# Own weight blocks and recurrence levels laid between the thirds of the prefix projections, in one stretch of the program

### Which function is being tuned?

```python
def mixer_layer(x, pos, mem_k, mem_v, s0, attend, lb, g_norm, w_in, g_q, w_uq, g_kv, g_ho, w_branch, w_out):
    h = rmsnorm(x, g_norm)
    z = jnp.einsum('btd,de->bte', h, w_in)
    (cq, ckv_raw, kr, z_a, f_raw, qb_raw, i_raw, z_b, qc_raw, z_c, g_raw) = jnp.split(z, ...)
    ...
    o_a = attend(q_nope, q_pe, ckv, k_pe)
    f = lb + (1.0 - lb) * jax.nn.sigmoid(f_raw.astype(jnp.float32))
    o_b, s_new = hgrn2_recurrence(jax.nn.silu(qb_raw).reshape(hk), (1.0 - f).reshape(hk),
                                  jnp.log(f).reshape(hk), i_raw.reshape(b, t, B_HEADS, B_VDIM), s0)
    o_b = rmsnorm(o_b, g_ho).reshape(b, t, BRANCH_WIDTH)
    o_c = cross_attn(qc_raw, mem_k, mem_v)
    o = jnp.stack([o_a * jax.nn.silu(z_a), o_b * jax.nn.silu(z_b), o_c * jax.nn.silu(z_c)], axis=2)
    proj = jnp.einsum('btne,ned->btnd', o, w_branch)
    gate = jax.nn.sigmoid(g_raw.astype(jnp.float32)).reshape(b, t, N_BRANCH, D_MODEL).astype(x.dtype)
    y = jnp.einsum('btd,de->bte', jnp.sum(gate * proj, axis=2), w_out)
    return x + y, ckv, k_pe, s_new.astype(x.dtype)
```

### What was edited?

The own blocks that came in a block of the program of their own are put between the thirds of the prefix projections. The heads' decay blocks come first, then the rotary block, then the two latent blocks. Of the 59 blocks (the 3 latent query blocks are now split as the others are) 35 stand behind the 24 thirds of the 8 decay blocks, one or two behind each; 12 more, with the 8 levels, stand among the rotary and latent projections. The memory blocks come after them, and 4 merge gate blocks last. The high and the low part of the prefix weights have one buffer each (6 before); the raw ones have 2 (3 before). Own weights have a ring of 3 buffers and 3 pairs of parts (5 and 4 before), in a place that at first holds the raw value weights. The eviction of a group of two blocks becomes one of each block. The boundary between the two blocks of the program is gone.

```diff
 ALL_BLOCKS = 4 + KVC + 1 + HB
-GROUPS = [("latent query", 3)] + [("recurrence query", 2)] * 4 + [("memory query", 2)] * 2
-GROUPS += [("memory key", 2)] * 2 + [("memory value", 2)] * 2
-GROUPS += [("branch gate", 2)] * 6 + [("merge gate", 2)] * 12
-LEAD = GROUPS[0][1]
+GROUPS = [("latent query", 2), ("latent query", 1)] + [("recurrence query", 2)] * 4 + [("memory query", 2)] * 2
+GROUPS += [("branch gate", 2)] * 6 + [("merge gate", 2)] * 4
+EARLY_GROUPS = len(GROUPS)
+GROUPS += [("merge gate", 2)] * 6 + [("memory key", 2)] * 2 + [("memory value", 2)] * 2 + [("merge gate", 2)] * 2
 FIRST = [sum(n for _, n in GROUPS[:i]) for i in range(len(GROUPS) + 1)]
+EARLY, BLOCKS = FIRST[EARLY_GROUPS], FIRST[-1]
...
-        RAW, SPLIT = 3, 6
...
-        RING = 5
...
-        PARTS = 4
...
+        ORDER = list(range(B_F, ALL_BLOCKS)) + [B_KR] + list(range(B_LAT, B_KR))
+        KR_AT, LAT_AT = HB, HB + 1
+        W = DC * 128
...
+        IN_USE = 3
+        own_high_at, own_low_at = own_at + IN_USE * W, own_at + 2 * IN_USE * W
+        late_at = own_low_at + IN_USE * W // 2
...
+        RAW = 2
+        prefixRaw = [rounded(f"raw_weights{i}", late_at + W * i, DC, 128, F32) for i in range(RAW)]
+        wHigh = rounded("weights_high", late_at + RAW * W, DC, 128)
+        wLow = rounded("weights_low", late_at + (RAW + 1) * W, DC, 128)
...
+        ring_at = [own_at + W * i for i in range(IN_USE)]
+        ring = [Arena(x, x + W).take(DC, 128) for x in ring_at]
+        ownHigh = [rounded(f"own_weights_high{i}", own_high_at + W * i, DC, 128) for i in range(IN_USE)]
+        ownLow = [rounded(f"own_weights_low{i}", own_low_at + W // 2 * i, DC, 128, BF16) for i in range(IN_USE)]
...
+        vRaw = [rounded(f"value_weights{i}", own_at + W * i, DC, 128, F32) for i in range(4)]
...
+        def load_own(sp, k):
+
+            if k >= IN_USE:
+                wait_low(sp, k - IN_USE)
+            sp.dma_start(ring[RING_PLACES[k]], block_source(k)).then_inc(s_w[RING_PLACES[k]], 16)
...
         def own_high(act, k):
-            act.wait_ge(s_w[k % RING], 16 * (k // RING + 1))
-            if k >= PARTS:
-                act.wait_ge(s_used, k - PARTS + 1)
-            nc.scalar.copy(ownHigh[k % PARTS], ring[k % RING]).then_inc(s_ohi, 1)
+            act.wait_ge(s_w[RING_PLACES[k]], loaded(k))
+            if k >= IN_USE:
+                act.wait_ge(s_used, k - IN_USE + 1)
+            nc.scalar.copy(ownHigh[k % IN_USE], ring[RING_PLACES[k]]).then_inc(s_ohi, 1)
...
+        def summed(dve, k):
+            dve.wait_ge(s_used, k + 1)
+            g = max(g for g in range(len(GROUPS)) if FIRST[g] <= k)
+            nc.vector.tensor_reduce(group_out(g)[:, k - FIRST[g], :], block_parts(k), AX.X, ALU.add).then_inc(s_gs, 1)
...
+        def own_block(pe, k):
+            g = max(g for g in range(len(GROUPS)) if FIRST[g] <= k)
+            if bank_user(k) is not None:
+                pe.wait_ge(s_gs, bank_user(k) + 1)
+            out = bank(group_bank(g) + k - FIRST[g], n=2 * OWN)
+            pe.wait_ge(s_ohi, k + 1)
+            for c in range(DC):
+                nc.tensor.matmul(out, ownHigh[k % IN_USE][:, c, :], hParts[:, c, :], start=c == 0, stop=False,
+                                 skip_group_check=True)
+            wait_low(pe, k)
+            for c in range(DC):
+                mm = nc.tensor.matmul(out[:, 0:OWN], ownLow[k % IN_USE][:, c, :], hBf[:, c, :], start=False,
+                                      stop=c == DC - 1, skip_group_check=True)
+            mm.then_inc(s_used, 1)
+
+        STEPS = [(n, p) for n in range(HB) for p in range(3)]
+
+        def own_after(i):
+
+            return range(EARLY * i // len(STEPS), EARLY * (i + 1) // len(STEPS))
...
+                for k in range(IN_USE):
+                    sp.wait_ge(s_wl, k + 1)
+                    load_own(sp, k)
+                for i, (n, p) in enumerate(STEPS):
+                    if p == 1:
+                        weights(n + 2)
+                    for k in own_after(i):
+                        load_own(sp, k + IN_USE)
+                load_own(sp, LATE + 3)
...
+                def weights(n):
+                    act.wait_ge(s_bw[n % RAW], 16 * (n // RAW + 1))
+                    if n:
+                        act.wait_ge(s_bl, n)
+                    if n == LAT_AT:
+                        act.wait_ge(s_bp, LAT_AT)
+                    elif n:
+                        act.wait_ge(s_hu, n - (n > KR_AT))
+                    if n == KR_AT:
+                        nc.scalar.copy(wHigh[:, :, 0:64], prefixRaw[n % RAW][:, :, 0:64]).then_inc(s_bh, 1)
                     else:
-                        nc.scalar.copy(wHigh[b % SPLIT], raw[b % RAW]).then_inc(s_bh, 1)
+                        nc.scalar.copy(wHigh, prefixRaw[n % RAW]).then_inc(s_bh, 1)
...
+                for i, (h, p) in enumerate(STEPS):
+                    if p == 1:
+                        weights(h + 1)
+                    if p == 2:
+                        act.wait_ge(s_be, h + 1)
+                        nc.scalar.activation(sig[h % 2], sig[h % 2], ACT.Sigmoid).then_inc(s_sg, 1)
+                    blocks(own_after(i))
+                    if p == 2 and h >= 1:
                         turned(h - 1)
...
+                for k in range(IN_USE):
+                    own_low(dve, nc.vector, k)
+
+                def low(k):
+                    if k + IN_USE < BLOCKS:
+                        own_low(dve, nc.vector, k + IN_USE)
+
+                def follow(k):
+
+                    summed(dve, k)
+                    low(k)
...
+                for i, (h, p) in enumerate(STEPS):
+                    if p == 2:
+                        keep_floor(h)
+                    if i == 2:
+                        chain.link(nc.vector.memset(runs[:, 0:1], 1.0))
+                    blocks(own_after(i))
+                    if p == 2:
+                        decay(h)
+                follow(LATE)
+                keep_rotary()
+                follow(LATE + 1)
+                follow(LATE + 2)
+                dve.wait_ge(s_st, HB)
+                nc.vector.memset(attNew, 0.0).then_inc(s_zero, 1)
+                dve.wait_ge(s_lev, 16)
+                dve.wait_ge(s_zero, 2)
+                level(0)
+                follow(LATE + 3)
+                level(1)
+                keep_latent(0)
+                level(2)
+                follow(LATE + 4)
...
+                def low(n):
+                    pool.wait_ge(s_bh, n + 1)
+                    if n == KR_AT:
+                        nc.gpsimd.tensor_tensor(wHigh[:, :, 64:128], prefixRaw[n % RAW][:, :, 64:128], wHigh[:, :, 0:64].bitcast(F32),
                                                 ALU.subtract).then_inc(s_bl, 1)
                     else:
-                        nc.gpsimd.tensor_tensor(wLow[b % SPLIT], raw[b % RAW], high, ALU.subtract).then_inc(s_bl, 1)
-                pool.wait_ge(s_hph, 1)
-                nc.gpsimd.tensor_tensor(hParts[:, :, OWN:2 * OWN], hOwn, hParts[:, :, 0:OWN].bitcast(F32), ALU.subtract)
+                        if n:
+                            pool.wait_ge(s_bp, n)
+                        nc.gpsimd.tensor_tensor(wLow, prefixRaw[n % RAW], wHigh.bitcast(F32), ALU.subtract).then_inc(s_bl, 1)
...
+                def project(n, p):
+                    last = 1 if n == KR_AT else 2
+                    w, x = ((wHigh, hHigh), (wHigh, hLow), (wLow, hHigh))[p]
+                    if p == 0:
+                        pe.wait_ge(s_bh, n + 1)
+                        if n:
+                            pe.wait_ge(s_be, n)
+                    if p == last or n == KR_AT:
+                        pe.wait_ge(s_bl, n + 1)
+                    for c in range(DC):
+                        for s in range(3):
+                            mm = nc.tensor.matmul(bank(s, n=SPAN), w[:, c, :], x[c][:, SPAN * s:SPAN * s + SPAN],
+                                                  start=p == 0 and c == 0, stop=p == last and c == DC - 1)
+                    if p == 1 and n != KR_AT:
+                        mm.then_inc(s_hu, 1)
+                    if p == last:
+                        mm.then_inc(s_bp, 1)
...
+                pe.wait_ge(s_root, 5)
+                for i, (h, p) in enumerate(STEPS):
+                    project(h, p)
+                    if i == 0:
+                        pe.wait_ge(s_ve, PT + 2)
+                        pe.wait_ge(s_hb, 1)
+                        pe.wait_ge(s_ident, 16)
+                    for k in own_after(i):
+                        own_block(pe, k)
+                        if k == FIRST[3] - 1:
+                            query_sum()
+                    if p == 2 and h >= 2:
+                        state(h - 2)
+                    if i == 5:
+                        pe.wait_ge(s_root2, 1)
+                    if p == 2 and h >= 1:
+                        turn(h - 1)
+                project(KR_AT, 0)
+                own_block(pe, LATE)
+                state(HB - 2)
```

(175 more changed lines are left out.)

1181 lines of the change are left out of this document (526 added, 655 removed).

### Where does the old version spend its time?

The page is one execution under the profiler, slowest core; times in us unless marked ns, Lnnn a source line. Parts: engine busy times, 40 slices in busy tenths (PEclk is TensorE's granted clock), DMA queues, the critical chain, the costliest instruction groups (busy, mean ns, idle before and its releaser), DMA issues. The chain is left out here.

```text
span 541.0 us, 8608 instructions; the slowest of 8 cores (531.0 to 541.0 us)
## 1 busy us (share of the span) xinstructions
PE 495.3 (92%) x3635; PEld 442.5 (82%) x3635; DVE 315.0 (58%) x401; ACT 209.1 (39%) x311; POOL 115.0 (21%) x79
## 2 busy tenths in 40 slices
PE   4999999999999998778987999998999798999975
PEld 2888899999999997767977998897976467668864
DVE  4892400365333336598999997398725663343733
ACT  5852320122111116376743455284425423221542
POOL 0660071133000002140044530002004430001830
PEclk9999999999999999897996999998999899999978
DMA  8840052113100000896464566376505753801601
GB/s 225 292 130 22 1 156 73 45 41 123 74 39 0 1 1 0 269 294 218 166 233 157 164 213 214 113 225 193 148 0 176 262 171 86 280 1 32 244 0 42
DMA packets 23768, 69.32 MB, mean 128 GB/s; under 512 B 3153, under 2 KB 5489, under 8 KB 23601
## 3 DMA queue, kind: packets, MB, share of 16 engines
q1 hardware_dynamic: 22034, 63.53, 36.5%
q0 software_dynamic: 1408, 4.72, 2.7%
q10 hardware_dynamic: 288, 0.52, 0.3%
HBM read 65.42 MB, written 2.29 MB: 125 GB/s over the span
## 5 line engine op out<-in xcount | busy, mean ns | idle before, releaser
L236 DVE TENSOR_TENSOR own_weights_low<-sb,own_weights_high 128x1024 bf16<-128x1024 f32 x56 | 71.8, 1321 | 10.8 <-ACT own_weights_high L232 5.5
L232 ACT CAST own_weights_high<-sb 128x1024 fp32r<-128x1024 f32 x56 | 57.4, 1045 | 47.0 <-PE ps L1069 35.2
L1062 PE MATMUL ps<-own_h_parts,own_weights_high 128*128 128x272 f32 x384 | 62.5, 306 | 5.0 <-ACT own_weights_high L232 2.9
L1062 PEld LDWEIGHTS ps<-own_h_parts,own_weights_high 128*128 128x128 f32 x384 | 52.9, 197 | 6.5 <-issue 4.7
L552 PE MATMUL ps<-h_high,weights_high 128*128 128x344 f32 x264 | 44.0, 322 | 0.6 <-DVE sb L462 0.6
L552 PE MATMUL ps<-h_low,weights_high 128*128 128x344 f32 x264 | 43.5, 320 | 0.0
L384 ACT ACTIVATE sb<-sb 128x1032 f32<-128x1032 f32 x8 | 8.5, 1067 | 88.4 <-DVE sb L462 88.4
L552 PEld LDWEIGHTS ps<-h_high,weights_high 128*128 128x128 f32 x264 | 41.7, 188 | 0.9 <-DVE sb L462 0.8
L552 PEld LDWEIGHTS ps<-h_low,weights_high 128*128 128x128 f32 x264 | 42.0, 188 | 0.0
L552 PE MATMUL ps<-h_high,weights_low 128*128 128x344 f32 x240 | 39.6, 320 | 0.0
L462 DVE TENSOR_TENSOR sb<-ps,sb 128x1032 f32<-128x1032 f32 x8 | 9.9, 1233 | 48.7 <-PE ps L552 48.7
(11 more groups left out here) (319 smaller groups left out, 945.9 us busy)
## 6 DMA issues: line engine op xcount, KB each, us to landing
sb<-w_own SPq DMA_DIRECT2D x48, 512.0 KB, 4.7
raw_weights<-w_all SPq DMA_DIRECT2D x14, 512.0 KB, 3.8
sb<-w_branch SPq DMA_DIRECT2D x24, 256.0 KB, 6.4
sb<-w_mem SPq DMA_DIRECT2D x8, 512.0 KB, 8.4
sb<-w_out SPq DMA_DIRECT2D x8, 512.0 KB, 7.8
tokens<-x_t SPq DMA_DIRECT2D x7, 516.0 KB, 11.4
raw_weights<-w_own SPq DMA_DIRECT2D x3, 512.0 KB, 3.4
sb<-w_uq SPq DMA_DIRECT2D x3, 512.0 KB, 6.2
```

The costliest lines, as they stand in the source:

```text
L232: nc.scalar.copy(ownHigh[k % PARTS], ring[k % RING]).then_inc(s_ohi, 1)
L236: engine.tensor_tensor(ownLow[k % PARTS], ring[k % RING], ownHigh[k % PARTS].bitcast(F32), ALU.subtract)\
L1062: nc.tensor.matmul(out, ownHigh[k % PARTS][:, c, :], hParts[:, c, :], start=c == 0, stop=False, skip_group_check=True)
```

### What were the times without the change?

| what | value |
|---|---|
| median of 3 runs | 542.04 us (541.89 to 543.91) |
| the profiled execution: its time | 542.84 us |
| its span, slowest core (cores from 531.0) | 541.0 us |
| TensorE (PE) busy | 495.3 us, 92% |
| its weight loads (PEld) busy | 442.5 us, 82% |
| VectorE (DVE) busy | 315.0 us, 58% |
| ScalarE (ACT) busy | 209.1 us, 39% |
| GpSimd (POOL) busy | 115.0 us, 21% |
| HBM read, written | 65.42 MB, 2.29 MB |

### What was expected?

TensorE was taken as the engine that counts between about 60 and 380 us. From 542 us, 25 us of idle time and low clock were taken off and 8 us of new waits added: 525 us, range 512 to 541 us.

### Did it help?

Run time went down by 1.7%.

| kernel | time, us | ratio to before, 95% interval |
|---|---|---|
| before | 542.67, median of 4 runs | 1 |
| changed | 532.9 and 533.4 | 0.9826 [0.9802, 0.9849] |

The change makes the kernel faster by 1.7%, some 9.5 us. Runs in a slower state, most of them with a die at a lower clock, are left out of the times and ratios of this document, among them two more of the changed kernel. The profiled execution took 533.37 us, with a span of 531.0 us on core 6, the slowest (cores from 520.0 us); before it was core 6 as well, with 541.0 us.

A forecast was written before the change was run, and what follows sets the result against it.

The forecast's parts named there:

- The full first part has nothing to win and takes the blocks without waits: 60 to 200 us: TensorE busy 139.44 of 140 us; VectorE's 85 us free takes 59 us of own-block work.
- The strongest way to the other side: TensorE waits 1 us at each of 24 thirds: 24 + 8 us lost, 549 us; slower by over 0.5%: 0.14.
- What can be won: 20 us of idle time and 5 us of low clock: 200 to 380 us: TensorE's 20 us idle plus 5 us of low clock, 25 us in all.
- The clock's term: 200 to 380 us: of 12 us of low clock, the part that fell on work, put at 5 us.
- New waits of 8 us: Later stretch: closer levels, a shared VectorE queue, close memory work and a smaller ring give back 8 us.
- VectorE's queue at the levels: Levels one block or a third apart, sharing VectorE's queue with 12 own blocks and latent evictions; within the 8 us.
- the ring's depth: Memory's rounding, scales and turning of own keys close behind, on three buffers instead of five; within the 8 us.
- Behind 380 us nothing changes: After 380 us of the trace, the kernel was forecast to stay as it was.

### Why was the prediction right, and where its size was off?

**Direction and range.** The forecast was 525 us, in a range of 512 to 541 us, with 0.79 for faster. Measured was a ratio of 0.9826 [0.9802, 0.9849], 533 us: faster, inside the range, by 9.5 us instead of 17.

**The main cause of the gain** is that TensorE's idle time in the changed stage fell from 20.7 us (60 to 380 us of the trace before) to 13.2 us (60 to 370 us after) and its busy time from 299.3 to 296.8 us, with as many matmuls (2338 and 2340). Two placements carry it. The own blocks between the thirds of the projections use time that VectorE and ScalarE had free: TensorE stays busy 169.40 of 170 us while VectorE's share goes from 54.96 of 140 us to 107.71 of 170 us. With these 35 blocks put in one row behind the decay projections the kernel took 563 us, 1.039 of before, since three ring buffers give a block every 2.46 us and TensorE needs 1.9. And the latent projections between the levels cover VectorE's updates: with the levels put behind them the kernel took 540.7 us, 0.9955, so 7.1 of the 10.7 us by which the stage had become shorter were lost again. The two losses, 28.2 and 7.1 us of the stage, are more than the gain and so are not shares of it. What the going of the boundary between the two blocks of the program brings by itself, where 5.1 us of the old waits stood, was not run alone and stays open.

**The full first part has nothing to win and takes the blocks without waits.** Right. The strongest way to the other side, a wait at each of the 24 thirds of the decay projections, did not come: 0.6 us in 170 us.

**What can be won: 20 us of idle time and 5 us of low clock.** The idle time to be had was there: waits of 15.2 us at the boundary, the memory's rounding and the levels went away. The clock's term, put at 5 us without a working, was too large. The clock's shortfall was 12 us before and (0.03 x 50) + (0.11 x 45) + (0.05 x 35) = 8.2 us after, and the busy time fell by 2.5 us: new waits brought the low clock with them.

**New waits of 8 us.** This is the step that was mis-sized most: idle time of 12.6 us stands in the late stretch, 240 to 370 us. With 4.6 us too little here and 2.5 us too much for the clock, the two terms make up the 7 us between the 17 us that were forecast and the 10 us by which the trace's span is shorter. The forecast looked for them in VectorE's queue at the levels and in the ring's depth, and only 1.7 us at a level is of that kind. The larger ones come from the order in two queues. One load of own weights stood in the in-order queue of loads behind the wait for the rotary key, and ScalarE passed that on to the first level, 3.3 us on the slowest core; with that load ahead the stage was 3.3 us shorter in the mean of the cores, and the kernel took 0.9776 [0.9712, 0.9839] of before. Two sigmoids stood on ScalarE ahead of a square root that TensorE needed, with 1.28 us of table load each way, 2.4 us and a clock of 0.66 behind; with them moved the stage was 5.1 us shorter, and the kernel took 0.9785 [0.9690, 0.9881]. With both edits it took 523.2 us, 0.9644 [0.9576, 0.9712], and the stage was 8.1 us shorter: these two waits, with the low clock behind them, are as large as the 8 us by which the forecast was short, and TensorE's idle time left in the late stretch, 4.2 + 3.5 = 7.7 us, is near the 8 us put for new waits. The 2.7 us at the end of the stretch, where the low part of the last block but one stands behind four reciprocals of VectorE (4.1 us), wasn't tried.

**Behind 380 us nothing changes.** Right: from the first query matmul of the stage behind to the end it is 164.1 us before and 164.0 us after, in the mean of the eight cores.

The Trainium skill's page "ScalarE: Activation LUTs", section "What ACT_TABLE_LOAD costs", gives about 1283 ns for the load and about 1380 ns for a drain. The trace agrees on the first, 1.28 us; of a drain nothing is seen here: in the changed kernel, at 316.84 us, the sigmoid starts 1.29 us after the load's start, and the load 0.02 us after the rounding ahead of it.

### What carries over to other kernels?

Filler work belongs between the pieces of a long full stretch, in portions that the ring's reserve can carry. With a ring of three buffers, one or two blocks behind each third of a projection cost 0.6 us of waits, four or five behind each whole projection 0.8% of the kernel's time more, 35 in a row 28 us of the stage more. When such a move is priced, follow each engine's instruction queue through the merged stretch, the queue of loads too: a load behind a wait that it doesn't need, or an activation ahead of one that TensorE waits for, takes back much of what was won: here such two cost 8.1 us of the stage, beside the 10.7 us by which it had become shorter. Price a wait of 2 to 3 us with the clock that falls behind it, since the wait for the memory's square root was 2.4 us on the slowest core, 2.1 us in the mean of the cores, and taking it away gave 5.1 us of the stage.

### What was not expected of the hardware?

- After TensorE's idle 3.3 us the first level's 16 matmuls took 3.63 us; without the wait they took 2.00 us. The granted clock over 250 to 260 us was 0.83, and 1.00 without. The cores of the changed kernel bear it out: 0.83 on the four where this wait was 2.9 to 3.6 us, 1.00 on the four where it was 0.5 to 0.9 us.
- The stretch of the heads, where light matmuls (8 to 128 columns wide) alternate with memory blocks (256 wide), ran at the full clock where no wait preceded it: 1.00 over 320 to 330 us on 7 of 8 cores (0.83 on the eighth), against 0.62 to 0.83 with a wait of 0.9 to 2.4 us.
- With 35 blocks in one row, a ring of three 512 KB buffers, with loads that land 4.7 us after their issue (the median there), gave a block each 2.46 us while the DMA engines were busy only 0.67 of the time, at 197 GB/s. Load, high part and low part, 4.7 + 1.05 + 1.3 us for three blocks, are 2.35 us a block, so the cycle bounds it and not the bandwidth.
